# Recurrence with four chunks of a piece on the off-diagonal tiles and one state transition per chunk

## What was changed

- A piece's 8 chunks are inverted together, in tiles of 512 columns instead of two of 256. Chunks 0 to 3 stay on the two diagonal 64x64 tiles of the array (`same`). Chunks 4 to 7 are kept with the two heads' halves exchanged, and their products go to the two off-diagonal tiles (`cross`), into the next PSUM bank. `both` issues the two kinds in turn.
- In the update of the inverse, chunks 4 to 7 need the operand on the other half of the partitions: two ScalarE copies a level (`c20` to `c24`, `cX0` to `cX4`) move it there.
- For each chunk the state's transition is computed ahead of the scan: `LV` and `BX` (all on the diagonal tiles), `PB`, `KV` and `BL`, with copies of their results by ScalarE (`cLV`, `cBX`, `cPB`) and a transposed A (`TA`, `ctA`). A step of the scan is then one product (`PS`), the decayed state on GpSimd (`SP`) and the update on VectorE (`S`). The ScalarE copies `rhs_sb` and `SA` of each chunk are gone.
- The outputs of the core's own four chunks in every second piece are computed behind the scan in `RSA`, `RK4`, `RBX`, `RBX4`.
- The inversions of two pieces are in flight at once. Each engine follows a list of its own for two pieces (`ORDER`), and TensorE's waits for free PSUM come from a table.
- Two products that were taken over all 128 rows (`ss`, `bo`) are taken on the two 64x64 diagonal blocks.
- In the output projection the four matmuls per slot of the last scan round are gone; 40 go ahead of the last `yt`, the rest follow.
- Buffers are laid out anew, and some semaphores are shared with the attention.

```diff
-            return 4 * j + (j // 2 if g else 0) + i
+        BK_A, BK_T, BK_Q, BK_X, BK_Y = 0, 2, 4, 6, 7
+
+        ORDER = {
+            "PE": (
+                ("KV", -2), ("RBX4", -3), ("U3", -1), ("G", 0), ("TK", 0), ("BX", -2), ("TR", -1), ("PB", -2), ("BL", -2),
+                ("PS1", -2), ("ss", 1), ("W1", 0), ("L", 0), ("PS2", -2), ("W4", -1), ("U1", 0), ("PS3", -2), ("yt", -3),
+                ("TV", -1), ("PS4", -2), ("U4", -1), ("W2", 0), ("PS5", -2), ("ga", -3), ("LV", -1), ("W5", -1), ("TB", 0),
+                ("PS6", -2), ("U2", 0), ("TV", 0), ("PS7", -2), ("U5", -1), ("G", 1), ("TA", 0), ("BX", -1), ("KV", -1),
+                ("RBX", -1), ("bo", 1), ("W3", 0), ("PB", -1), ("BL", -1), ("TB", 1), ("PS0", -1), ("W1", 1), ("U3", 0),
+                ("ss", 2), ("PS1", -1), ("U1", 1), ("PS2", -1), ("W4", 0), ("LV", 0), ("PS3", -1), ("W2", 1), ("PS4", -1),
+                ("U4", 0), ("TK", 1), ("PS5", -1), ("U2", 1), ("TA", 1), ("PS6", -1), ("W5", 0), ("L", 1), ("RSA", -1),
+                ("U5", 0), ("RK4", -1), ("W3", 1),
+            ),
...
+        def steps(engine):
+
+            for q_ in range(-1, NR // 2 + 4):
+                for e, k in ORDER[engine]:
+                    j = 2 * q_ + k
+                    if 0 <= j <= NR and not (j < 2 and e in PREPARES):
+                        yield e, j
+
+        def level(j, m):
+
+            return 5 * (j // 2) + m
+
+        def state(j, c):
+
+            return 15 * (j // 2) + 8 * (j % 2) + c
+
+        def passed(j, c):
+
+            return 14 * (j // 2) + (8 * (j % 2)) + c
...
-            def heads(o, a, b, start):
+            def same(o, a, b, start):
+
+                for hh in HH:
+                    ins = mm(o[hh, :], a[hh, :], b[hh, :], start)
+                return ins
+
+            def cross(o, a, b, start):
 
                 for i, hh in enumerate(HH):
-                    a_i, b_i = (t[i] if isinstance(t, tuple) else t for t in (a, b))
-                    ins = mm(o[hh, :], a_i[hh, :], b_i[hh, :], start)
+                    ins = mm(o[HH[1 - i], :], a[hh, :], b[hh, :], start)
                 return ins
 
-            def a_of(j, c8):
-
-                return Ac[:, j % 3, c8 * C:(c8 + 1) * C]
-
-            def four(o, a, b):
+            def tok(c8):
+
+                return slice(c8 * C, (c8 + 1) * C)
+
+            def inner(bank):
+
+                v = banks(bank, 2)
+                return lambda c8: v[:, NA + c8 * C:NA + (c8 + 1) * C]
+
+            def both(o, a, b, start=True):
 
                 for c in range(4):
-                    ins = heads(o[:, c * C:(c + 1) * C], a(c), b(c), c == 0)
+                    same(o(c), a(c), b(c), start and (start is True or c == 0))
+                    ins = cross(o(c + 4), a(c + 4), b(c + 4), start and (start is True or c == 0))
                 return ins
 
-            def stage(s, g, j):
-                a, u3 = j % 2, g == 1 and j % 2 == 1
-                A_, T_ = banks(BK_A[g]), banks(BK_T[g])
-                tok = [slice((g * 4 + c) * C, (g * 4 + c) * C + C) for c in range(4)]
-                low, high = slice(0, 256), slice(256, 512)
-                m = s // 2
-
-                def turn(i, src):
-
-                    pe.wait_ge(t_free[g], turns(j, g, i))
-                    four(T_[:, low], src, lambda c: i_c).then_inc(t_full[g], 1)
-
-                if s == 0:
+            def straight(o, a, b):
+
+                for c in range(4):
+                    same(o(c), a(c), b(c), True)
+                    ins = same(o(c + 4), a(c + 4), b(c + 4), True)
+                return ins
+
+            A_, T_, Q_, X_ = inner(BK_A), inner(BK_T), inner(BK_Q), inner(BK_X)
...
+                elif e in ("W1", "W2", "W3", "W4", "W5"):
+                    m = int(e[1])
+                    pe.wait_ge(xt[a], level(j, m))
+                    wait_free(e, j)
+                    both(A_, lambda c: Mh[a][:, c, :], lambda c: X[a][:, c, :]).then_inc(wf[a], 1)
+                elif e in ("U1", "U2", "U3", "U4", "U5"):
+                    m = int(e[1])
+                    pe.wait_ge(wr[a], level(j, m))
+                    pe.wait_ge(xr[a], level(j, m))
+                    wait_free(e, j)
+                    w, x_ = (lambda c: Wc[a][:, c, :]), (lambda c: XT[a][:, c if c < 4 else c + 4, :])
+                    if m < LEVELS - 1:
+                        both(T_, w, x_).then_inc(uf[a], 1)
                     else:
-                        pe.wait_ge(xr[g], 5 * j + m - 1)
-                    pe.wait_ge(t_free[g], turns(j, g, U_K if s < 5 else U_V if s < 9 else U_R + (s == 11 and u3)))
-                    four(T_[:, high], lambda c: Wc[g][:, c, :], lambda c: XT[g][:, c, :]).then_inc(uf[g], 1)
-                if s in TURN_AT:
-                    if m > 1:
-                        pe.wait_ge(xr[g], 5 * j + m - 1)
-                    if s == 8:
-                        pe.wait_ge(v_in[a], 16 * (j // 2 + 1))
-                    turn(TURN_AT[s], {1: lambda c: Bc[:, a, tok[c]], 4: lambda c: Kc[:, a, tok[c]], 8: lambda c: vin[:, a, tok[c]]}[s])
-                elif s == 10 and u3:
-
-                    pe.wait_ge(rc_r, j // 2 + 1)
-                    pe.wait_ge(xr[g], 5 * j + m - 1)
-                    pe.wait_ge(t_free[g], turns(j, g, U_R))
-                    for i, L in enumerate((Bc, Kc)):
+                        both(T_, x_, w).then_inc(uf[a], 1)
...
+                elif e == "LV":
+                    pe.wait_ge(l_ready, j + 1)
+                    pe.wait_ge(tv_r, j + 1)
+                    wait_free(e, j)
+                    straight(T_, lambda c: Lc[a][:, c, :], lambda c: Vtk[a][:, c, :]).then_inc(lv_f, 1)
+                elif e == "BX":
+                    pe.wait_ge(xc[a], level(j, LEVELS - 1))
+                    pe.wait_ge(tb_r, j + 1)
+                    wait_free(e, j)
+                    ins = straight(T_, lambda c: Xf[a][:, c, :], lambda c: Btk[a][:, c, :])
+                    if a == 0:
+                        ins.then_inc(bx_f, 1)
+                elif e == "RBX":
+                    pe.wait_ge(tr_r, hp + 1)
+                    for c in range(4):
+                        ins = same(T_(8 + c), Xf[a][:, 4 + c, :], RBK[:, c, :], True)
+                    ins.then_inc(bx_f, 1)
+                elif e == "PB":
+                    pe.wait_ge(bx_r, j + 1)
+                    pe.wait_ge(ta_r, j + 1)
+                    wait_free(e, j)
+                    both(T_, lambda c: Atk[a][:, c, :], lambda c: BXs[:, c, :]).then_inc(pb_f, 1)
+                elif e == "KV":
+                    pe.wait_ge(tk_r, j + 1)
+                    pe.wait_ge(tv_r, j + 1)
+                    if j == 0:
                         wait_tile_out(pe, 25)
-                    if n >= 2:
-                        pe.wait_ge(s_ready, n)
-                    heads(B_[:, 2 * C:3 * C], Ktk[a][g][:, c, :], Vtk[a][g][:, c, :], True)
-                    heads(B_[:, 0:C], Lc[a][g][:, c, :], Vtk[a][g][:, c, :], False)
-                    pe.wait_ge(s_ready, n + 1)
-                    heads(B_[:, 0:C], a_of(j, c8), S[:], False).then_inc(rhs_full, 1)
-                elif ph == 1:
-                    if u3:
-                        if c == 0 and hp >= 1:
-                            pe.wait_ge(y_sb, hp)
-                            pe.wait_ge(z_r, hp)
-                        heads(Y_[:, yc], Rc[:, hp % 2, yc], S[:], c == 0)
-                    pe.wait_ge(xr[g], 5 * j + 5)
-                    pe.wait_ge(rhs_sbr, n + 1)
-                    heads(B_[:, C:2 * C], Xf[a][g][:, c, :], rhs_sb[:], False).then_inc(sa_full, 1)
-                else:
-                    pe.wait_ge(sa_sbr, n + 1)
-                    heads(B_[:, 2 * C:3 * C], Btk[a][g][:, c, :], SA[:], False).then_inc(ds_full, 1)
-                    if u3:
-                        heads(Y_[:, yc], RBc[:, c, :], SA[:], False)
-                        ins = heads(Y_[:, yc], RKc[:, c, :], Vtk[a][g][:, c, :], False)
-                        if c == 3:
-                            ins.then_inc(y_full, 1)
-
-            def prep(e, r):
-                hp, pc = r // 2, r % 2
-                if e == "ss":
-
-                    pe.wait_ge(ksq_r, r + 1)
-                    if r >= 2:
-                        pe.wait_ge(bon_r, r // 2)
-                    if r >= 1:
-                        pe.wait_ge(ss_e, r)
-                    if r >= 5:
-                        pe.wait_ge(z_r, (r - 3) // 2)
-                    if r == 0:
+                    elif a:
+                        pe.wait_ge(s_ready, state(j, 0))
+                    else:
+                        pe.wait_ge(s_ready, state(j, 0))
+                    both(Q_, lambda c: Ktk[a][:, c, :], lambda c: Vtk[a][:, c, :], "first")
+                elif e == "BL":
+                    pe.wait_ge(bx_r, j + 1)
+                    pe.wait_ge(lv_r, j + 1)
+                    both(Q_, lambda c: BXs[:, c, :], lambda c: LVs[a][:, c, :], False).then_inc(q_f, 1)
```

(179 more changed lines are left out.)

589 lines of the change are left out of this document (283 added, 306 removed), and 40 rows, old and new, of tables (FREED, FREED_ENDS, ORDER, PREP_AT).

## The computation

```python
def wkv7_scan(r, decay, k, v, a, b):
    """S_t = S_{t-1} diag(decay_t) + (S_{t-1} a_t) b_t^T + v_t k_t^T ;  y_t = S_t r_t"""
    ...
    def step(S, inp):
        r_t, w_t, k_t, v_t, a_t, b_t = inp
        sa = jnp.einsum('bhvk,bhk->bhv', S, a_t)
        S = S * w_t[:, :, None, :] + sa[..., None] * b_t[:, :, None, :] + v_t[..., None] * k_t[:, :, None, :]
        y = jnp.einsum('bhvk,bhk->bhv', S, r_t)
        return S, y
```

## Baseline

| | before |
|---|---|
| median of three runs | 1176.23 us |
| profiled execution, its own time | 1176.48 us |
| span of its slowest core (core 7) | 1174.5 us |
| spans of the 8 cores | 1163.5 to 1174.5 us |
| mean granted TensorE clock of the cores | 0.976 to 0.993 of full speed |
| TensorE matmul busy | 1111.3 us, 95% of the span |
| TensorE weight load busy | 989.3 us, 84% |
| VectorE busy | 603.5 us, 51% |
| ScalarE busy | 461.2 us, 39% |
| GpSimd busy | 295.7 us, 25% |
| chain that ended last, share by engine | TensorE 84%, VectorE 9%, issue 3% |
| first and last product `ps<-XT,Wc` of the inversions | 288.5 and 686.9 us |

### Profiler output for the unedited kernel

The page is one execution under the profiler, slowest core; times in us unless marked ns, Lnnn a source line. Parts: engine busy times, 40 slices in busy tenths (PEclk is TensorE's granted clock), DMA queues, the critical chain, the costliest instruction groups (busy, mean ns, idle before and its releaser), DMA issues.

```text
span 1174.5 us, 35730 instructions; the slowest of 8 cores (1163.5 to 1174.5 us)
## 1 busy us (share of the span) xinstructions
PE 1111.3 (95%) x15624; PEld 989.3 (84%) x15624; DVE 603.5 (51%) x1159; ACT 461.2 (39%) x1130; POOL 295.7 (25%) x317
## 2 busy tenths in 40 slices
PE   4999999999899999999998999899999989799997
PEld 2847777887888898988887878799999979599997
DVE  4781114133777777777775542866656574530002
ACT  3143335222455555555654431544444442520001
POOL 0000111122544445445453321322223310200000
PEclk9999999999999999999999978999999989899999
DMA  7413343412121111211115022365565534458870
GB/s 254 144 57 141 143 161 126 152 54 92 43 71 40 39 40 39 73 42 40 40 40 181 4 79 67 120 188 185 173 194 181 179 92 158 151 173 303 289 256 18
DMA packets 45049, 141.54 MB, mean 121 GB/s; under 512 B 4768, under 2 KB 6944, under 8 KB 44896
## 3 DMA queue, kind: packets, MB, share of 16 engines
q1 hardware_dynamic: 39360, 119.29, 31.8%
q0 software_dynamic: 5392, 19.86, 4.3%
q10 hardware_dynamic: 144, 0.11, 0.0%
HBM read 121.94 MB, written 17.30 MB: 119 GB/s over the span
## 4 chain that ended last, share of the span: by engine, by line
PE 84%; DVE 9%; issue 3%; ACT 1%; DMA 1%; POOL 0%; DVEq 0%; ACTq 0%
PE ps L659 84%; DVE Wc L1666 1%; DMA h<-xT 1%; DVE y L1816 1%; DVE Lc L1658 1%; DVE Mh L1654 1%; DVE S L1690 1%; DVE xn L1837 1%; DVE Ac L1714 0%; DVE Mh L1656 0%; DVE T L1703 0%; PE ps L1128 0%; DVE st L1922 0%; DVE sc L1919 0%; DVE h L1571 0%
## 5 line engine op out<-in xcount | busy, mean ns | idle before, releaser
L659 PE MATMUL ps<-xhl,cwh 128*128 128x256 f32 x768 | 141.4, 285 | 2.3 <-POOL xhl L636 1.4
L659 PEld LDWEIGHTS ps<-xhl,cwh 128*128 128x128 f32 x768 | 119.9, 192 | 4.3 <-POOL xhl L636 2.2
L1375 ACT ACTIVATE cwh<-ring 128x1024 fp32r<-128x1024 f32 x74 | 78.7, 1063 | 104.6 <-PE ps L659 104.4
L659 PE MATMUL ps<-XT,Wc 64*64 64x64 f32 x2560 | 106.2, 221 | 10.5 <-DVE Wc L1666 4.2
L659 PEld LDWEIGHTS ps<-XT,Wc 64*64 64x64 f32 x2560 | 89.0, 135 | 31.0 <-issue 20.3
L659 PE MATMUL ps<-xhl,cwl 128*128 128x256 f32 x384 | 108.6, 283 | 0.0
L659 PE MATMUL ps<-X,Mh 64*64 64x64 f32 x2560 | 104.3, 220 | 0.6 <-DVE X L1662 0.5
L599 POOL TENSOR_SCALAR SP<-S,pend 128x64 f32<-128x64 f32 x120 | 65.1, 542 | 129.5 <-DVE S L1690 106.4
L659 PEld LDWEIGHTS ps<-X,Mh 64*64 64x64 f32 x2560 | 90.6, 136 | 2.2 <-issue 1.0
L1670 DVE STREAM_TRANSPOSE X<-ps 128x256 f32<-128x256 f32 x128 | 57.3, 448 | 57.5 <-PE ps L659 56.6
L1763 DVE TENSOR_TENSOR cwl<-ring,cwh 128x1024 fp32r<-128x1024 f32 x52 | 64.1, 1235 | 41.8 <-ACT cwh L1375 41.7
(11 more groups left out here) (237 smaller groups left out, 2551.0 us busy)
## 6 DMA issues: line engine op xcount, KB each, us to landing
ring<-wt SPq DMA_DIRECT2D x120, 512.0 KB, 4.6
craw<-wt SPq DMA_DIRECT2D x40, 512.0 KB, 5.4
wst<-wt SPq DMA_DIRECT2D x26, 512.0 KB, 3.9
kv_scratch<-ost POOLq DMA_DIRECT2D x16, 512.0 KB, 2.9
wa_scratch<-ost POOLq DMA_DIRECT2D x16, 512.0 KB, 2.9
T<-wa_scratch SPq DMA_DIRECT2D x32, 256.0 KB, 4.0
kin<-kv_scratch SPq DMA_DIRECT2D x16, 256.0 KB, 3.4
vin<-kv_scratch SPq DMA_DIRECT2D x16, 256.0 KB, 3.8
```

The source lines that it names most:

```text
L659: return pe.matmul(o, a, b, start=start, stop=stop, skip_group_check=True)
L1375: act.activation(c_hi_tile(n), ring[:, n % RING, :], ACT.Copy).then_inc(cw_hi, 1)
```

## On the chip

Slower: a run takes 2.4% more time than it did.

The changed kernel takes 1205.12 us (median of four runs, 1204.14 to 1205.97) against 1177.32 us for the kernel before beside it: a ratio of 1.0238, with a 95% interval of 1.0211 to 1.0265. It is slower by 28 us, outside the predicted range of 1065 to 1190 us.

A forecast was written before the change was run, and what follows sets the result against it. The prediction took TensorE to bound the recurrence at 25 us a piece. A pitch of about 20 us takes 80 us off over 16 pieces, about 15 us return at the ends: 65 us off, 1111 us, range 1065 to 1190.

The forecast's parts named there:

- a piece of 20 us instead of 25 us: Recurrence: three engines nearly equal under fixed orders give a pitch of about 20 us, 80 us off over 16 pieces.
- 15 us lost at the ends: Both ends of the recurrence: longer pipeline and projection matmuls no longer hidden in the last scan cost about 15 us.
- with sums and gaps TensorE needs 17 us a piece: TensorE in a piece: 152 products on four tiles cost 11.1 us, the other 38 cost 4.4 us, plus sums and gaps.
- the gain of 1.6: Products spread over four tiles: tiles sharing rows overlap, gain 1.6, so 152 products cost 11.1 us a piece.
- 17 us of VectorE and 16 to 17 us of ScalarE a piece: Recurrence: wider tiles cut VectorE from 18.4 us; ScalarE loses about 3.6 us of copies and gains about 7 us.
- The rival: Four-tile products: weight loads for the same rows take turns, piece 26 us, kernel 1205 us; slower by over 0.5%: chance 0.23.
- a lower clock through gaps on TensorE: TensorE: gaps lower the clock, 0.66 in the stretch from 680 us before, making the kernel slower; no chance of its own.

## Review

### Why the prediction was wrong

The prediction was 1111 us, 65 us less than before; the kernel takes 1205.12 us beside 1177.32 us, 28 us more. Its sum was a piece of 20 us instead of 25 us, 80 us off over 16 pieces, with 15 us lost at the ends. Measured were a piece of 24.9 us on average and 30 us lost at the ends: the pieces gave back 3 us in all, so the kernel is slower by about what the ends cost.

**The main cause.** A piece, eight chunks of two heads, did not get shorter, because TensorE was held by the delivery of its instructions. A piece has 190 products for two heads, each four matmul instructions and four weight loads, so about 760 matmuls. The trace of the changed kernel has 8283 matmuls in the 280 us from 360 to 640 us: 4.26 us for 126, 25.7 us for 760, and 25.7 us is what a piece takes in this steady part (24.9 us is the average that takes in the quicker first pieces, 25.0 us the steady piece before the change). In these 280 us there are 44 pauses of TensorE of more than 0.5 us before a matmul that no engine releases. They come at distances of 126 matmuls or a multiple of that, 41 of them in the midst of a group of equal instructions, and each ends 1.2 to 1.7 us after a packet of the instruction queue landed; a packet holds 252 of TensorE's instructions. With all four-tile groups issued as a quarter of the instructions, the same columns on the same tiles (which computes other values, as one chunk's weights serve four), the kernel took 1119.18 us and a piece 19.5 us (20.0 us in the steady part); with only the four transposes so, 1174.14 us and 22.8 us. Pauses without a releaser ahead of matmuls were 64.2 us of 280 us in the changed kernel, which is 5.9 us a piece, and 3.7 us in the kernel with all groups wide.

**The step that failed** is "with sums and gaps TensorE needs 17 us a piece". It priced the products by the columns that pass the tiles and put the supply of instructions at nothing, though the products went from about 170 to 190 and each of their instructions has to come faster too: at 17 us a piece it asked for 126 matmuls in 2.8 us, where the changed kernel got 126 in 4.26 us over the 280 us, and where two packets of the instruction queue, 252 instructions each, start no less than 3.2 us apart on any core in the trace of any run. The trace of the kernel before had a hint of it: there 126 matmuls took 280/7538 x 126 = 4.7 us, close to this pace, and waits named "issue" up to 3.7 us long were already present. A second, smaller part of the same step: the 17 us allow 1.5 us for sums, lone products and gaps, which were 5 us of a piece before, and no reason was given; in the changed kernel TensorE is busy 203.0/280 x 25.7 = 18.6 us a piece, pauses not counted.

**The four tiles.** That tiles which share rows of the array run side by side was right, and the gain of 1.6 was too small: 32 instructions on four tiles start over 0.48 us, 16 on two tiles over 0.47 us. The Trainium skill (TensorEngine Tiling (Array Packing), Key Properties) says that different tiles can load weights and multiply in parallel; the trace agrees, 15 ns per instruction against 29 ns. But with all products put back on the diagonal tiles, by this pace 9 us more work on TensorE a piece, the kernel took 1222.59 us: the placement that could have saved 9 us a piece saves 0.9 us.

**The other engines.** Predicted were 17 us of VectorE and 16 to 17 us of ScalarE a piece. Measured over 280 us: 185.9/280 x 25.7 = 17.1 us and 175.8/280 x 25.7 = 16.1 us. The mask of W (the masked product of an inversion level) costs 684 ns for 512 columns, where it cost 421 ns for 256. The pitch of about 20 us, which the prediction gave for three engines so nearly equal, was reached where instructions were no limit: 19.5 us with all groups wide. What sets those 19.5 us was not tested.

```profile
L1791 DVE TENSOR_TENSOR Wc<-ps,cb 128x512 f32<-128x512 f32 x80 | 54.8, 684 | 43.4 <-PE ps L723 43.2
```

**The ends.** The 15 us given for them were 30 us: 14 at the start, where the first inversion now waits for the whole preparation of the second piece, and 16 behind the last piece's first step. They are what makes the kernel slower and not merely no faster; the prediction named both places and gave them half of what they cost. Moving that preparation behind the first products gave 1200.21 us, ratio 1.0166 (1.0135 to 1.0196) against 1.0238; putting 35 projection matmuls back into the last scan gave 1200.99 us, ratio 1.0182 (1.0156 to 1.0207). Together that is some 9 of the 30 us by the medians and 15 by the ratios, if they add up, which was not run; what makes up the rest was only read from the trace.

**The rival.** The prediction named one way to a slower kernel: that the tiles gain nothing, with a piece of 26 us and 1205 us in all. The time agrees with the 1205.12 us by luck. Its own terms give more, as 20 products at 0.117 us are 2.3 us, so a piece of 27.3 us and some 1228 us with the ends; and the mechanism is another, since the tiles gained twofold and the supply of instructions took the gain. It added that a lower clock through gaps on TensorE would work the same way. The granted clock did fall, from 1.00 to 0.95 in the inner 280 us, but with all groups wide it was 0.97 there and a piece took 19.5 us, so it is not what held the kernel.

**The kernel before** was not held by instructions: with 72 matmuls fewer in each piece, the columns unchanged, it took 1176.46 and 1179.25 us, against 1179.43 us, and TensorE was busy 266 of 280 us, as with the narrow transposes. So the change moved the kernel from two tiles busy nearly all the time, at 25.0 us a piece, to a limit by instructions, at 25.7 us a piece.

### What to carry to other kernels

Count TensorE's instructions as well as its columns. When small float32 products are packed onto more tiles, each product is still two matmuls and two weight loads. A plan that asks for 126 matmuls in much less than the pace that any trace of the kernel has shown (here 4.3 us with four tiles, 4.7 us before) did not get it here. What helped was fewer, wider instructions; that needs products that share their weights, which these do not, so in this kernel the gain is a price and not yet a remedy. The sign to look for is a pause called "issue" in the midst of a group of equal instructions that comes back after a fixed count or a multiple of it. And a longer software pipeline has its price at both ends: compare the first and the last piece, and the steady pitch, not only the average.

### What the runs showed of the hardware

- TensorE pauses of 0.9 to 2.5 us came after every 126 matmuls with their weight loads, in four stretches running, once the four tiles used instructions at 15 ns each. Over 280 us, 44 pauses of more than 0.5 us stood at multiples of 126 matmuls from each other, and each ended 1.2 to 1.7 us after a packet of the instruction queue had landed. The Trainium skill (Runtime: NRT & Kernel Launch, Instruction fetch mechanics) describes instructions refilled in 16 KiB blocks of 256 by a DMA queue of their own; the trace agrees, with packets of 2.20 MB / 134 = 16.4 KB and 252 array instructions between pauses. The same section takes the fetch to be mostly hidden; here the measurement decides, and it was not: it cost 5.7 us of a steady piece of 25.7 us (20.0 us with the four-tile groups at a quarter of the instructions).
- Four 64x64 tiles, two of them sharing each half of the rows, ran at twice the rate of two: 32 instructions in 0.48 us.
- With pauses on TensorE the granted clock fell to 0.95 over the inner recurrence, and to 0.50 from 715.6 to 737 us, in the last piece, where TensorE had just stood idle for 4.1 us (up to 712.48 us) and was busy 13.2 of 21.4 us. With 35 projection matmuls put between the state products it was busy 18.1 us, and the clock was 0.50 as well.
